# Gate-matrix stage of a PEER layer: another tile order, octets spread evenly over tiles, and the gate product on another engine

## What was changed

- The tiles go in the order 0, 1, 2, 4, 3. The 48 octets are spread over the four later tiles, 12 beside each (SPREAD); none is left for the end.
- The product of B and the gates leaves GpSimd, which did one operation of 128x1024 per octet. ScalarE does it in eight operations of 128x128, a token each, with the token's column of gates as the scale. It then copies out the octet before.
- The save of the matrices is now issued ahead of the moves of the picks of the last tile.

```diff
-            order = [4, 3, 0, 1, 2]
-            FIRST = TILES - DT
-            octets = lambda i: P // OCT if i < DT else 0
+            order = [0, 1, 2, 4, 3]
+            OCTS = DENSE // OCT
+            SPREAD = OCTS // (TILES - 1)
+            tile_of = lambda o: o * OCT // P
...
+                def spread(n, first, count):
+                    return range((n - 1) * SPREAD + first, (n - 1) * SPREAD + first + count) if n else ()
...
 # TensorE
-                    turn(FIRST)
-                    for n in range(FIRST, TILES):
-                        i = order[n]
-                        with pe.Fori(0, octets(i) // NAB) as o4:
+                    for n in range(1, TILES):
+                        if n <= DT:
+                            turn(n - 1)
+                        with pe.Fori(0, SPREAD // NAB) as o4:
...
 # ScalarE
+                    def gated(o):
+                        act.wait_ge(onehots_ready, o + 1)
+                        for k in range(OCT):
+                            b = ABs[o % NAB][:, 1, k]
+                            last = act.activation(b, b, ACT.Copy, scale=routeT[:, 2, o * OCT + k:o * OCT + k + 1])
+                        last.then_inc(b_ready, 1)
+
+                    def out(o):
+                        g = o * OCT // TG
+                        if o * OCT % TG == 0:
+                            act.wait_ge(g_saved[g % 2], g // 2 * 16 + 16)
+                        for q in (2 * o, 2 * o + 1):
+                            at4 = q * 4 % TG
+                            act.wait_ge(g_done, q + 1)
+                            act.copy(stg[:, g % 2, :, at4:at4 + 4], ps[:, 4 + q % 4, :].rearrange("p (t e) -> p e t", t=4)).then_inc(g_out, 1)
...
+                    exponentials(0)
+                    routes_out(0)
+                    for n in range(1, TILES):
+                        for m, o in enumerate(spread(n, 0, SPREAD)):
+                            gated(o)
+                            if o:
+                                out(o - 1)
+                            if m == 1 and 1 < n <= DT:
+                                routes_out(n - 1)
+                            if m == 8:
+                                exponentials(n)
+                    out(OCTS - 1)
...
 # GpSimd
-                    def gated(n, first, count):
-                        for o in of_octets(n, first, count):
-                            ab = ABs[o % NAB][:, 1]
-                            pool.wait_ge(onehots_ready, o + 1)
-                            pool.tensor_tensor(ab, ab, bc(routeT[:, 2, o * OCT:(o + 1) * OCT], 2, P), ALU.mult).then_inc(b_ready, 1)
...
 # VectorE
                                 if m and h % 4 == 3:
-                                    onehots(n - 1, 2 * m - 2 + h // 4, 1)
+                                    onehots(n, 2 * m - 2 + h // 4, 1)
...
-                        onehots(n - 1, 8, 2)
+                        onehots(n, 8, 1)
...
-                            onehots(n - 1, 10 + c, 1)
+                            onehots(n, 9 + c, 1)
...
-                        onehots(n - 1, 12, 4)
+                        onehots(n, 11, 1)
+                        if 1 <= n <= DT:
+                            dve.wait_ge(t_out, n)
...
-                    dve.wait_ge(t_out, DT)
-                    onehots(TILES - 1, 0, 16)
```

More of the change, by code:

```diff
@@ L1739, in trunk @@
                 g_saved = (g_saved0, g_saved1)
-                def of_octets(n, first, count):
-                    if n < 0:
-                        return ()
-                    i = order[n]
-                    return range(i * P // OCT + first, i * P // OCT + min(first + count, octets(i)))
+                def spread(n, first, count):
+                    return range((n - 1) * SPREAD + first, (n - 1) * SPREAD + first + count) if n else ()
                 def lookup(n, c, r):
@@ L1754, in turn @@
                         pe.wait_ge(route_ready, n + 1)
-                        if n > FIRST:
-                            pe.wait_ge(t_out, n - FIRST)
+                        if n:
+                            pe.wait_ge(t_out, n)
                         for k in range(3):
@@ L1761, in _ @@
                     pe.sem_inc(g_out, 4)
-                    turn(FIRST)
-                    for n in range(FIRST, TILES):
-                        i = order[n]
-                        with pe.Fori(0, octets(i) // NAB) as o4:
+                    for n in range(1, TILES):
+                        if n <= DT:
+                            turn(n - 1)
+                        with pe.Fori(0, SPREAD // NAB) as o4:
                             for s in range(NAB):
-                                o = o4 * NAB + (i * P // OCT + s)
+                                o = o4 * NAB + ((n - 1) * SPREAD + s)
                                 pe.wait_ge(g_out, o * 2 + 2)
@@ L1774, in _ @@
                                         last.then_inc(g_done, 1)
-                        if n + 1 < TILES:
-                            turn(n + 1)
                 @block.scalar
@@ L1783, in exponentials, with routes_out @@
                         act.activation(ex[0:w], ex[0:w], ACT.Exp).then_inc(exp_done, 1)
-                    def routes_out(n):
-                        i = order[n]
-                        act.wait_ge(t_done, n - FIRST + 1)
+                    def routes_out(i):
+                        act.wait_ge(t_done, i + 1)
                         act.copy(routeT[:, :, i * P:(i + 1) * P], ps[:, 0, 0:3 * P].rearrange("p (k t) -> p k t", k=3)).then_inc(t_out, 1)
+                    def gated(o):
[4 more added lines that the diff above has]
+                        last.then_inc(b_ready, 1)
@@ L1825, in _ @@
                         r = slice(0, min(P, TOK - order[n] * P))
-                        gated(n - 1, 0, 4)
                         if n + 1 < TILES:
                             candidates(n + 1)
-                        gated(n - 1, 4, 8)
                         for c in range(2):
@@ L1833, in _ @@
                             pool.tensor_tensor(e, e, bc(SIf[r, :, c], 2, TOPK), ALU.mult).then_inc(looked_up, 1)
-                        gated(n - 1, 12, 4)
-                    gated(TILES - 1, 0, 16)
                 @block.vector
@@ L1841, in onehots @@
                     def onehots(n, first, count):
-                        for o in of_octets(n, first, count):
+                        for o in spread(n, first, count):
+                            if o * OCT % P == 0:
+                                dve.wait_ge(t_out, tile_of(o) + 1)
                             if o >= NAB:
@@ L1858, in _ @@
                                                   lambda h: dve.max_index(TI[r, h, 8:16], TV[r, h, 8:16], src[:, h]))):
-                            if n > FIRST and m == 1:
-                                dve.wait_ge(t_out, n - FIRST)
                             for h in range(PK_HEADS):
@@ L1891, in _ @@
                             dve.sem_inc(b_picks, 1)
-                    dve.wait_ge(t_out, DT)
-                    onehots(TILES - 1, 0, 16)
                 @block.sync
                 def _(sp):
+                    with sp.Fori(0, NTG // 2) as it:
+                        for sg in range(2):
+                            sp.wait_ge(g_out, it * (TG // 2) + (sg + 1) * (TG // 4) + 4)
+                            sp.dma_start(gd[:, :, bass.ds(it * 2 + sg, 1)].rearrange("p n g e t -> p n (g e t)"),
+                                         stg[:, sg].rearrange("p (n e) t -> p n (e t)", e=2)).then_inc(g_saved[sg], 16)
                     half = TOPK * PK_HEADS // 2
@@ L1901, in _ @@
                     sp.wait_ge(b_halved, 32)
[L1902 to L1906, removed]
                     for sg in range(2):
```

## The computation

```python
def route_and_mix(xb):
    q = (xb @ wq).reshape(TB, PK_HEADS, 2, PK_HALF)
    s = jnp.einsum('thcd,hcnd->thcn', q, keys)
    sv, si = lax.top_k(s, PK_TOPK)
    cand = (sv[:, :, 0, :, None] + sv[:, :, 1, None, :]).reshape(TB, PK_HEADS, PK_TOPK * PK_TOPK)
    cidx = (si[:, :, 0, :, None] * PK_NKEYS + si[:, :, 1, None, :]).reshape(TB, PK_HEADS, PK_TOPK * PK_TOPK)
    tv, ti = lax.top_k(cand, PK_TOPK)
    eidx = jnp.take_along_axis(cidx, ti, axis=-1).reshape(TB, PK_HEADS * PK_TOPK)
    gate = jax.nn.softmax(tv, axis=-1).reshape(TB, PK_HEADS * PK_TOPK)
    act = jax.nn.gelu(jnp.einsum('td,tjd->tj', xb, u_tab[eidx]))
    return jnp.einsum('tj,tjd->td', gate * act, v_tab[eidx])
```

## The kernel as it stood

| what | value |
|---|---|
| time, median of 3 runs (range) | 5084.44 us (5082.71 to 5089.52) |
| profiled execution: its own time, span | 5096.14 us, 5094.3 us |
| TensorE busy (matmul) | 3915.0 us, 77% |
| VectorE busy | 3642.8 us, 72% |
| ScalarE busy | 1549.5 us, 30% |
| GpSimd busy | 2533.1 us, 50% |
| mean granted clock of TensorE, share of full speed | 0.857 |

### Its profile

One profiled execution on the slowest core, in us unless ns is written; L12 is line 12 of the kernel. 1 busy time (PEld: TensorE's weight loads), 2 busy tenths in 40 slices (PEclk: granted clock), 3 DMA queues, 4 the chain that ended last, 5 costly groups with the idle time before them and its releaser, 6 DMA issues. The chain is left out here.

```text
span 5094.3 us, 77114 instructions
## 1 busy us (share of the span) xinstructions
PE 3915.0 (77%) x29074; PEld 3577.1 (70%) x29074; DVE 3642.8 (72%) x5442; ACT 1549.5 (30%) x2740; POOL 2533.1 (50%) x1244
## 2 busy tenths in 40 slices
PE   6966484852569999999979654848425699999998
PEld 5945484851459999999969444847424699999997
DVE  2064634488979999999920646345889799999998
ACT  2131211211234444444321322112112344444443
POOL 2300010224678888888722001012267788888886
PEclk9966676986789999999989667769767899999999
DMA  3111001101479999999821200012014899999997
GB/s 110 61 54 34 2 12 42 61 17 33 97 220 341 339 341 342 337 342 344 301 75 56 68 15 2 12 42 69 9 43 99 260 345 337 340 344 340 338 343 271
DMA packets 474206, 870.83 MB, mean 171 GB/s; under 512 B 223072, under 2 KB 279200, under 8 KB 473088
## 3 DMA queue, kind: packets, MB, share of 16 engines
q1 hardware_dynamic: 363392, 465.13, 27.4%
q0 software_dynamic: 110592, 402.70, 21.6%
HBM read 805.56 MB, written 61.58 MB: 170 GB/s over the span
## 5 line engine op out<-in xcount | busy, mean ns | idle before, releaser
L2104 DVE SCALAR_TENSOR_TENSOR arena<-arena 128x1024 f32<-128x1024 f32 x384 | 1024.8, 2669 | 1.7 <-DMA arena<-u_rows,arena 1.7
L2030 POOL TENSOR_TENSOR u_split<-arena,u_split 128x1024 fp32r<-128x1024 f32 x256 | 685.3, 2677 | 116.7 <-ACT u_split L1977 114.0
L154 PE MATMUL ps<-x_split,u_split 128*128 128x384 f32 x2048 | 689.3, 337 | 54.0 <-POOL u_split L2030 53.9
L156 PE MATMUL ps<-x_split,u_split 128*128 128x384 f32 x2048 | 688.6, 336 | 0.0
L155 PE MATMUL ps<-x_split,u_split 128*128 128x384 f32 x2048 | 687.8, 336 | 0.0
L2023 POOL DMA_INDIRECT arena<-u_rows,arena x384 | 620.9, 1617 | 121.5 <-issue 65.3
L2074 PE MATMUL ps<-w_split,c_split 128*128 128x512 f32 x1536 | 600.1, 391 | 0.0
L2073 PE MATMUL ps<-w_split,c_split 128*128 128x512 f32 x1536 | 599.8, 390 | 0.0
L2072 PE MATMUL ps<-w_split,c_split 128*128 128x512 f32 x1536 | 597.4, 389 | 0.0
L2026 POOL DMA_INDIRECT arena<-pk_v,arena x384 | 463.5, 1207 | 165.0 <-DVE arena L2112 84.8
L335 POOL TENSOR_TENSOR w_split<-arena,w_split 128x2048 fp32r<-128x2048 f32 (+1 forms) x54 | 245.7, 4555 | 529.5 <-ACT w_split L329 529.5
(11 more groups left out here) (367 smaller groups left out, 8491.6 us busy)
## 6 DMA issues: line engine op xcount, KB each, us to landing
arena<-pk_u SPq DMA_DIRECT2D x256, 512.0 KB
arena<-pk_v SPq DMA_DIRECT2D x256, 512.0 KB
g_scratch<-arena SPq DMA_DIRECT2D x24, 2048.0 KB, 11.3
arena<-g_scratch SPq DMA_DIRECT2D x128, 384.0 KB
arena<-w_in SPq DMA_DIRECT2D x28, 1024.0 KB, 5.4
arena<-pk_wq SPq DMA_DIRECT2D x16, 1024.0 KB, 6.3
arena<-cache_k SPq DMA_DIRECT2D x32, 256.0 KB, 2.7
arena<-cache_v SPq DMA_DIRECT2D x32, 256.0 KB, 3.3
```

The costliest lines, as they stand in the source:

```text
L154: pe.matmul(out, lhi, rhi, start=(n == 0), stop=False)
L156: last = pe.matmul(out, llo, rhi, start=False, stop=(n == len(terms) - 1))
L2030: pool.tensor_tensor(us[:, e, 1], u_raw[:, e], us[:, e, 0].bitcast(F32), ALU.subtract).then_inc(u_ready, 1)
L2104: dve.scalar_tensor_tensor(ug[:, m], ug[:, m], 1.0, xt[:, member[m]], ALU.mult, ALU.mult, accum_out=hid[:, m:m + 1]).then_inc(dot_done, 1)
```

## A guess before measuring

Later tiles were taken at 65 us, with ScalarE's 52 hidden. Per layer 37 + 4 x 65 + 18 = 315 us against 365, a gain of 50, twice 100, less 5 for the drain: 4989 us, range 4960 to 5030.

## Timing with the edit

The edit saved 3.1% of the run time.

The kernel with the change takes 4927.41 us, median of 4 runs (4921.97 to 4930.68), against 5086.98 us for the kernel before, timed beside it (5082.71 to 5091.91): a ratio of 0.9689, 95% interval 0.9676 to 0.9701, so 159.6 us less. The forecast was 4989 us, 4960 to 5030: the direction held, the gain was larger than the range allowed.

What follows compares the result with a forecast made beforehand.

Steps and rivals of the forecast that it cites:

- the octets without a tile would go, and three lone tiles become one: Gate-matrix stage: three tiles in top-k alone, about 37 us each, become one; the last 16 octets, 82 us with drain, spread out.
- the product on ScalarE would stay hidden: Later tiles: ScalarE's products and copies take 4.3 us per octet, 52 us per tile, below the tile's 65.
- the term for a later tile: Each of four tiles with 12 octets: the old 83 us less four octets leaves 62, put at 65 us for lookup waits.
- The price of 5.2 us: VectorE's one-hots in the gate-matrix stage: 5.2 us per octet removed, from four that took 20.89 us.
- The drain: End of the gate-matrix stage, after the gating: about 18 us per layer, with 5 taken off the gain for possible growth.
- The strongest way to the other side: ScalarE's product at 0.65 us: 7.0 us per octet, 84 per tile, kernel about 5136 us; slower had chance 0.06.

## Afterwards

### Why the prediction was right in direction and too small

The main cause of the outcome: the product on GpSimd (one multiplication of 128x1024 per octet, that is for eight tokens) and VectorE's one-hots (one operation of 128x2048 per octet) do not run at the same time but hold each other up, and the change takes that product away. The same 434 VectorE instructions of a layer's stage were busy for 317.3 us before and 255.6 after, 61.8 of the 79.6 us that a layer gained; an octet's one-hot took 3.56 us in the mean before and 2.37 after. Giving GpSimd a multiplication of that size again, with a result that nobody waits for, brought VectorE to 299.8 us and the kernel from 4927.4 to 5019.7 us; filling memory with zeros for as long brought it to 4949.7 us only. So GpSimd's being busy is not enough, and the octets' waiting for it is a small part at most (5027.5 us where they did wait, 5019.7 where they did not, and the ranges overlap). What the runs separate is a multiplication, which reads SBUF, from a fill, which reads nothing; no run has GpSimd compute without reading, so that the reading is what counts is argued from the rule below.

The Trainium skill has this as a rule ("SBUF — State Buffer", section "Who interferes with whom"): a VectorE instruction with two SBUF inputs contends with a GpSimd instruction that reads SBUF, not with one that only writes it, and one with at most one SBUF input, outside the two-port modes, does not contend with GpSimd. The runs agree on each count: one-hots, which have two inputs and take 2.27 us alone, took 2.28 us beside the fills, and beside a GpSimd operation that reads they ended 2.14 us after it; top-k operations, which have one, were unchanged beside it (1.39 against 1.40 us for four).

Point by point:

- That the octets without a tile would go, and three lone tiles become one, was right. With the order alone changed the kernel took 5027.5 us, 62.5 less than before. VectorE's idle time in the first layer's stage fell from 47.7 to 35.0 us, and its busy time from 317.3 to 299.4.
- That the product on ScalarE would stay hidden was right. The forecast allowed ScalarE 4.3 us per octet and it needed 3.3. But the forecast looked at this move only as a price to be hidden. Done alone, with the old order, the move saved 82.5 us, more than the order did.
- The step that failed is the term for a later tile: "the 83 us of the old one less four octets", put at 65 us. It measured 58.6 us. Of the 83 us, 13.5 went when the product left GpSimd (the same tile with 16 octets took 69.5 us with only that changed), and 10.9 with four octets fewer, 2.7 us each; the forecast took off 18 in all. It had seen slow one-hots, four in 20.89 us, but charged their slowness only to the four octets that it removed, at 5.2 us each. Everything that remained, the other 12 octets and the index operations (1.9 us each in this tile, now 0.22), stayed in the 83 us at the durations that it had beside GpSimd's product. Four tiles at 6.2 us are 24.7 us per layer, 49 in all, of a miss of 62.
- The price of 5.2 us was also a misreading. The four one-hots ran from 1362.29 to 1383.18 us, and for most of that time GpSimd was not at the gates but at the two products of the lookup, which the change keeps:

```profile
1364.08 13.05 POOL L1833 TENSOR_TENSOR arena<-arena 128x2048 f32<-128x2048 f32 x2
```

- The drain was taken as 18 us plus 2.5 for the picks (the row numbers and gates for the next stage's gather), and measured 13.9. The 18 were counted from GpSimd's last product, at 1454.5 us, and held the last octets' matmuls and copies, which ended at 1459.1; now they end beside the last tile, at 1374.7, before VectorE's own last operation, and what is left is the save and the stage's end, 14.4 us after the last copy where it was 14.1. The picks added nothing that shows: the stage's last wait, 1.1 us, was for the save. That is 6.6 us per layer, 13 in all.
- The strongest way to the other side, a product of 0.65 us on ScalarE, did not come: eight took 2.44 us.

The two parts alone save 62.5 and 82.5 us, a sum of 145.0; both at once save 159.6, some 15 more. The intervals of the two single savings reach 12 to 14 us to either side, so the times alone do not settle this; the first layer's stage says the same, 30.7 and 41.5 us shorter with one part each and 79.6 with both. With the old order the 16 octets at the end run at ScalarE's 3.3 us, where a one-hot on VectorE needs only 2.3; beside a tile that limit disappears. This points the right way, but no run isolates it.

### What to carry to other kernels

Busy time in a profile contains time in which an instruction stands still because another engine holds it up. When the same instruction shows several durations, look for what runs on the other engine at the longer ones, and price a change that takes this away with the shortest; where another collision stays, as with the lookup here, keep its price in the sum. When work moves off GpSimd, re-time every two-input and every small VectorE operation that ran beside it, not only those that the change removes. And before a product is moved for its own cost, ask whether the engine that it comes from was holding another one up: here that was worth more than the reordering.

### What the runs showed of the hardware

- A VectorE one-hot of 128x2048 and a GpSimd multiplication or addition, both reading SBUF, take turns: a one-hot that overlapped one ended 2.14 to 2.15 us after it, about as long as it takes alone (2.27), and the profile counted the whole, up to 6.62 us, as busy. GpSimd's fills of the same total time, 1.96 us against 1.90 for a multiplication of 128x1024, left the one-hot at 2.28 us.
- Small VectorE operations were held too: the operations on 128x128 indices took 1.91 to 1.93 us beside GpSimd's products before and 0.22 after, and a conversion of 128x256 was held even beside fills (1.00 against 0.29 us).
- ScalarE's product of 128x128 with a scale read from memory took 0.39 us each, but eight in a row 2.44 us, so about 0.29 from one to the next. The Trainium skill ("ScalarE: Activation LUTs", section "What ACT_TABLE_LOAD costs") gives 186 ns plus 0.833 ns per column, 93 ns more for a per-partition operand read from memory, and 93 ns of overlap for neighbours; an estimate from these figures for 128 columns is 386 ns and, in a row, 293 ns, and the trace agrees.
